# A hybrid decoder step on one core: the prompt's attention units run from the last query tile to the first

## The chip, the core and the metric

The kernel runs on one core of one Trainium2 chip. The metric is device time in microseconds: the median of three executions. The core has TensorE (PE, with its weight loads as PEld), VectorE (DVE), ScalarE (ACT), GpSimd (POOL) and SyncE (SP), each with a queue of its own in program order; semaphores join them.

## What is computed

Two layers of a hybrid decoder, for a prompt of 512 tokens and for 8 sampled requests of 4 tokens each with 2048 cached positions. All arrays are float32. The part around the change is the attention of each layer (8 heads of 64, two KV heads, so 4 groups `g` per KV head `h`). For each query the reference sums three branches, each weighted by a gate:

```python
s = jnp.einsum('bthgd,bchd->bthgc', q_c, kc) * scale          # compressed keys, one per 16 tokens
o_cmp = einsum(_masked_softmax(s, mc), vc)
...                                                            # 16 best blocks of 64 keys, rotary
o_slc = einsum(_masked_softmax(s, ms), gv)
...                                                            # the last 512 keys, rotary
o_win = einsum(_masked_softmax(s, mw), vw)
return gates[..., 0:1] * o_cmp + gates[..., 1:2] * o_slc + gates[..., 2:3] * o_win
```

The prompt has only 8 blocks of 64, so its selected branch takes every block up to the query, and its window of 512 reaches back to the start. Both branches are plain causal attention over different keys. Query tiles are independent of each other: any order gives the same outputs.

## The kernel before

The step is written by hand, engine by engine, with semaphores; nothing reorders it. A first build records which semaphore value stands for which event, a second one uses these values, so a wait follows its event wherever the event moves. A layer runs: normalisation, input projection, recurrence, compression of the cached keys, then the attention (346 to 556 us in layer 0), then the output projection and the feed-forward part, which fill PE.

**Query tiles and units.** The prompt's 512 queries are four tiles `t0` to `t3` of 128. Tile `i` sees `L = 128 (i + 1)` keys. `prompt_units` cuts the work into 22 units of at most 512 score columns for each KV head: a unit of tile 0 takes all 4 groups (4 x 128 columns for each head), one of tile 1 two groups (2 x 256), one of tile 2 one group (384), one of tile 3 one group (512). So there are 2 units of `t0`, 4 of `t1`, 8 of `t2`, 8 of `t3`, half of each for the selected keys (`s`) and half for the window keys (`w`).

**What a unit does**, step after step:

- step n, PE `scores(n)`: the products of the queries and keys into two PSUM banks (L377, output `ps<-ov`). DVE `p_max` (L1864): one masked maximum for each group and head, so 8 instructions of 128 columns in tile 0, 4 of 256 in tile 1, 2 of 384 or 512 after that. ACT `p_exp` (L1384): as many exponentials.
- step n + 1, DVE `p_weights` (L1874, L1875), POOL `weigh` (L1118): as many scalings by gate over sum.
- step n + 2, PE `turn` (L546): 8 transposes of 128 (6 in tile 2), copied out of PSUM by DVE (L1545) for head 0 and by ACT (L1396) for head 1.
- step n + 3, PE `values` (L558): 16 products (12 in tile 2) added up in bank 6, one bank for the tile's whole output.

**What a tile does once**, for the compressed keys: PE `cmp_scores` at its first unit's step, with DVE `cmp_shift` (L1886 to L1891) and an exponential; DVE `cmp_weights` (L1896 to L1900) one step later; PE `cmp_turn` (L577), a copy; and PE `cmp_values` (L586) at its fourth step, which opens bank 6 and so waits until DVE has copied the tile before out of it (`copy_o`, L1906).

**The sampled requests** lie between these on fixed steps: six groups k0 to k5 (the window of four requests or the selected blocks of two) that begin at `BASE = (0, 2, 6, 9, 11, 15)`. Each transposes keys on DVE (`keys`, L1918, two long instructions for a pair), then has `scores0` and `scores1` on PE (32x32 tiles of the array, `32*32` in the rows), `turn` (L680, L692), `values` (`ar,vc`), and for k2 and k5 `output` (L712 on PE, eight copies L1991 on DVE).

One table, `plan`, lists all of this by step (step 0 begins at 346.09 us in layer 0, step 21 at 543.41), and PE, DVE, ACT and POOL each walk through it in its order. PSUM banks are handed out in rotation by `take`: banks 0 to 3 in pairs (`two`) for scores of both kinds, banks 4, 5, 7 singly (`three`) for transposes and sampled sums. `take` lets PE wait until the last reader of a bank is done, so what is taken, and in which step, sets who waits for whom:

```python
b = banks[cyc[c] % len(banks)]
cyc[c] += 2 if kind == "two" else 1
for x in range(b, b + width):
    if x in S.last_use:
        for s, n_ in freed(("psum", S.last_use[x])):
            pe.wait_ge(s, n_)
```

After the last unit PE waits for `copy_o` of the last tile and starts the output projection (L377, `128x272`). In layer 0 POOL then clears `ov2` (half of it holds the compressed values `vbd` that `cmp_values` reads) and issues eight indirect loads for layer 1.

Of the kernel before, what the change touches and what calls it, by code (L numbers as in the profile page):

```python
# [33 lines left out]
NH, HD, NKV, GR = 8, 64, 2, 4  # L34
# [79 lines left out]
class Counts:  # L114
# [8 lines left out]
    def sem(self, name):  # L123
        if name not in self.sems:
            self.sems[name] = self.ctx.enter_context(self.nc.semaphore(name))
            self.count[name] = 0
        return self.sems[name]

    def up(self, name, key=None, frees=(), by=1):


        self.count[name] += by
        if key is not None:
            self.table[name, key] = self.count[name]
        for buffer in frees:
            self.read.setdefault(buffer, {})[name] = self.count[name]
        return by

    def now(self, name):
        return self.count[name]  # L140

    def after(self, name, key):

        return self.known.table[name, key] if self.known else 1
# [7 lines left out]
def hybrid_step(nc, I, O, known=None):  # L152
    ctx = ExitStack()
    with ctx:
        S = Counts(nc, ctx, known)
        sem, up, now, after, freed = S.sem, S.up, S.now, S.after, S.freed
# [143 lines left out]
        a_prior = {n: max(m for m in range(n) if a_slot(m) == a_slot(n)) for n in range(len(loads)) if any(a_slot(m) == a_slot(n) for m in range(n))}  # L300


        prompt_units = [(i, br, tuple(range(g, g + (4, 2, 1, 1)[i]))) for i in range(4) for br in "sw" for g in range(0, GR, (4, 2, 1, 1)[i])]
        NU = len(prompt_units)
        first_unit = [min(n for n, u in enumerate(prompt_units) if u[0] == i) for i in range(4)]
        last_unit = [max(n for n, u in enumerate(prompt_units) if u[0] == i) for i in range(4)]
# [47 lines left out]
        def _(pe):  # L354
# [103 lines left out]
            for t, (t0, m) in enumerate(TT):  # L458
                pe.wait_ge(sem(f"x_loaded{t}"), after(f"x_loaded{t}", 0))
                for half in range(2):  # L460
                    b = take(("x", t, half), "quad")
                    for k in range(4):
                        i = nc.tensor.transpose(pst[:, b, k * m:(k + 1) * m], xin[0:m, t, (4 * half + k) * P:(4 * half + k + 1) * P], ident[0:m, 0:m])
# [261 lines left out]
            for l in range(DEPTH):  # L725
# [41 lines left out]
                for v in range(2):  # L767
                    for s in range(16):
                        i = mm(pst[0:1, b, v * P:(v + 1) * P], par[:, P_PE + 16 * v + s:P_PE + 16 * v + s + 1], w1[:, v, s, :], s == 0, s == 15)
# [48 lines left out]
                for v in range(2):  # L818
                    i = mm(pst[:, b, v:v + 1], sm_row[:, v * P:(v + 1) * P], ones[0:1, 0:1], True, True)
# [8 lines left out]
                for G in range(2):  # L828
                    i = mm(pst[:, b, 24 * G:24 * G + 24], cst[0:NS, K_REP + G * P:K_REP + (G + 1) * P], gates[0:NS, 4, :], True, True)
# [5 lines left out]
                prompt_attention(l)  # L835
                pe.wait_ge(sem("y_ready"), after("y_ready", (l, RJ - 1)))
                pe.wait_ge(sem("oT_copied"), after("oT_copied", (l, "s", 1)))
                pe.wait_ge(sem("oT_copied"), after("oT_copied", (l, 3)))
                mix = lambda k: yT[:, k, :] if k < 4 else hT[:, k - 4, :]
                for h in range(2):  # L840
                    for j in range(KT):
# [205 lines left out]
        def _(po):  # L1047
# [48 lines left out]
            for l in range(DEPTH):  # L1096
# [28 lines left out]
                if l < DEPTH - 1:  # L1125
                    po.wait_ge(sem("comb_ready"), after("comb_ready", (l, 1)))
                    po.wait_ge(sem("summed_values"), after("summed_values", ((l, "pair", 1, 2), 0)))
                    nc.gpsimd.memset(ov2[:, :], 0.0).then_inc(sem("wbd_zeroed"), up("wbd_zeroed", l + 1))
                    po.wait_ge(sem("wbd_zeroed"), now("wbd_zeroed"))
                    cache((l + 1) * A0 + 1)  # L1130
# [60 lines left out]
        def _(ac):  # L1191
# [73 lines left out]
            for l in range(DEPTH):  # L1265
# [105 lines left out]
                def p_exp(n):  # L1371
                    i, br, gs = prompt_units[n]
                    L, b = (i + 1) * P, psk((l, n, "S"))
                    ac.wait_ge(sem("neg_max"), after("neg_max", (l, n)))
                    if n >= 4:
                        ac.wait_ge(sem("p_weighed"), after("p_weighed", (l, n - 4, 1)))
                    for h in range(2):
                        m = 2 * n + h
                        if m >= 6:
                            for s, n_ in freed(("p", l, m - 6)):  # L1380
                                ac.wait_ge(s, n_)
                        for x in range(len(gs)):
                            col, mc = l_cols(n) + len(gs) * h + x, m_cols(n) + len(gs) * h + x
                            act(p_slot(m)[:, x * L:(x + 1) * L], pst[:, b + h, x * L:(x + 1) * L], ACT.Exp, scale=-1.0, bias=sm[:, mc:mc + 1],  # L1384
                                accum_out=sm[:, col:col + 1]).then_inc(sem("p_exp"), up("p_exp", (l, n), frees=[("psum", (l, n, "S")), ("nm", l, n)]))
                    ac.wait_ge(sem("p_exp"), now("p_exp"))
# [12 lines left out]
                def sample_part(part, k, G, e):  # L1399
                    u = (l, "win", G) if e is None else (l, "pair", G, e)  # L1400

                    if part == "turn" and e is not None:
                        for s, n_ in freed(("pt", l, k - 1)):
                            ac.wait_ge(s, n_)
                        ac.wait_ge(sem("turned"), after("turned", (u, "pt", 1)))
                        act(probs[:, 512:1024], bank(psk((u, "pt", 1))), ACT.Copy).then_inc(sem("copied_a"), up("copied_a", (u, "pt", 1), frees=[("psum", (u, "pt", 1))]))
                        ac.wait_ge(sem("copied_a"), now("copied_a"))
                    elif part == "scores1":
                        ac.wait_ge(sem("neg_max"), after("neg_max", u))
                        if e is None:  # L1410
                            act(sW[:, 0:544], sW[:, 0:544], ACT.Exp, bias=sm[:, 88:89], accum_out=sm[:, 90:91]).then_inc(sem("p_exp"), up("p_exp", u))
                            ac.wait_ge(sem("p_exp"), now("p_exp"))
                        else:
                            r = slice(32 * e, 32 * e + 64)
                            act(sQ[r, :], sQ[r, :], ACT.Exp, scale=-1.0, bias=sm[r, 89:90], accum_out=sm[r, 92:93]).then_inc(sem("p_exp"), up("p_exp", u))
                            ac.wait_ge(sem("p_exp"), now("p_exp"))
# [6 lines left out]
                for who_, what, n in plan:  # L1423
                    if who_ == "sample":
                        sample_part(what, *n)
                    elif (who_, what) == ("tile", "scores"):
                        ac.wait_ge(sem("cmp_shifted"), after("cmp_shifted", (l, n)))
                        if n:
                            ac.wait_ge(sem("turned"), after("turned", (l, n - 1, "c")))
                        act(pc_p, pc_s, ACT.Exp).then_inc(sem("cmp_exp"), up("cmp_exp", (l, n)))  # L1430
                        ac.wait_ge(sem("cmp_exp"), now("cmp_exp"))
                    elif who_ != "prompt":
                        continue
                    elif what == "scores":
                        p_exp(n)
                    elif what == "turn":
                        p_copy(n)
# [671 lines left out]
```

## Time and profile before

| | |
|---|---|
| median of 3 runs | 2301.5 us (2299.12 to 2302.33) |
| the profiled execution's own time | 2298.58 us |
| its span, first to last instruction | 2296.8 us |
| mean granted TensorE clock | 0.952 |
| PE busy | 2165.2 us (94%) |
| DVE, ACT, POOL busy | 788.2, 444.7, 364.6 us |

Times in the rows count from the first instruction. The granted clock is a share of full speed: 1.0 is 2.4 GHz, 0.5 is 1.2 GHz. A busy PE is one with matmuls in flight, at either level.

### The profile page before, as it was taken

What the parts mean: (1) busy time and instruction counts of PE and PEld (TensorE: products, weight loads), DVE (VectorE), ACT (ScalarE), POOL (GpSimd) and SP (SyncE); (2) the same over time, 40 slices, a digit from 0 to 9 for tenths busy, and PEclk for the clock granted to TensorE, in tenths of its full rate; (3) what the DMA queues carried; (4) which work ended last, traced back from release to release, by engine and by line L of the source; (5) the groups of instructions that cost most, each with busy time, mean ns of one, the idle gap of its engine ahead of it and who ended that gap; (6) DMA issues with size and microseconds to landing.
All of it is one profiled execution on the core that took longest, in us unless ns stands there. A gap on an engine that the chain in (4) does not pass through costs nothing.

```text
span 2296.8 us, 30286 instructions
## 1 busy us (share of the span) xinstructions
PE 2165.2 (94%) x12250; PEld 1739.6 (76%) x12250; DVE 788.2 (34%) x1649; ACT 444.7 (19%) x1014; POOL 364.6 (16%) x486
## 2 busy tenths in 40 slices
PE   6999996878999999999999999788899999999997
PEld 5789884546888888888887988644578888888886
DVE  3455326563332022022345623456624211211214
ACT  2331013223211011011224111222332111100111
POOL 2000212425110000000200022133421000000002
PEclk8999996879999999999999999878899999999998
DMA  9204432342242222222131053322312222222211
GB/s 278 75 1 139 147 124 107 114 140 87 83 124 74 74 68 70 74 74 74 51 79 32 20 193 119 148 111 103 91 30 73 83 74 73 68 71 74 74 37 45
DMA packets 246634, 205.22 MB, mean 89 GB/s; under 512 B 26808, under 2 KB 232352, under 8 KB 244064
## 3 DMA queue, kind: packets, MB, share of 16 engines
q1 hardware_dynamic: 231680, 126.13, 19.4%
q0 software_dynamic: 14816, 77.15, 9.2%
q8 instruction: 98, 1.61, 0.3%
q14 instruction: 40, 0.33, 0.0%
HBM read 197.09 MB, written 14.48 MB: 92 GB/s over the span
## 4 chain that ended last, share of the span: by engine, by line
PE 85%; DVE 8%; issue 2%; ACT 2%; SPq 2%; POOL 0%; DMA 0%; DVEq 0%; ACTq 0%
PE ps L377 71%; PE ps L497 5%; PE ps L498 5%; PE ps L558 2%; DVE ar L1918 1%; PE ps L546 1%; DVE ov L1693 1%; DVE ps L1864 1%; ACT ov L1384 1%; SPq L925 1%; SPq L917 0%; DVE wr L1918 0%; DVE ov L1705 0%; PE ps L586 0%; DVE ts L1545 0%
## 5 line engine op out<-in xcount | busy, mean ns | idle before, releaser
L377 PE MATMUL ps<-hT,wr 128*128 128x272 f32 x2304 | 540.1, 395 | 7.6 <-DMA wr<-in_w_in 6.9
L377 PEld LDWEIGHTS ps<-hT,wr 128*128 128x128 f32 x2304 | 440.3, 191 | 100.2 <-DMA wr<-in_w_in 7.3
L377 PE MATMUL ps<-hT,ar 128*128 128x272 f32 x1792 | 417.2, 393 | 0.8 <-ACT ov L1316 0.6
L377 PEld LDWEIGHTS ps<-hT,ar 128*128 128x128 f32 x1792 | 340.1, 190 | 72.2 <-issue 2.4
L377 PE MATMUL ps<-ov,wr 128*128 128x272 f32 x1024 | 240.7, 392 | 0.0
L377 PEld LDWEIGHTS ps<-ov,wr 128*128 128x128 f32 x1024 | 193.9, 190 | 39.5
L2030 DVE TENSOR_SCALAR ov<-ov,par 128x560 f32<-128x560 f32 x48 | 27.4, 571 | 458.0 <-ACT ov L1479 437.7
L377 PE MATMUL ps<-ov,ar 128*128 128x272 f32 x768 | 180.1, 393 | 2.0 <-DVE hT L1906 2.0
L377 PEld LDWEIGHTS ps<-ov,ar 128*128 128x128 f32 x768 | 145.5, 190 | 32.1 <-issue 2.4
L497 PE MATMUL ps<-ar,w 128*128 128x256 f32 (+1 forms) x576 | 166.1, 370 | 0.0
L498 PE MATMUL ps<-ar,w 128*128 128x256 f32 (+1 forms) x576 | 164.7, 367 | 0.0
L1159 POOL COPY ov<-ov 128x2 f32<-128x2 f32 x48 | 9.1, 189 | 838.3 <-ACT ov L1479 838.3
L1476 ACT ACTIVATE ov<-ps 128x272 f32<-128x272 f32 x48 | 19.1, 398 | 566.8 <-PE ps L377 566.8
L1118 POOL TENSOR_SCALAR ov<-ov,sm 128x128 f32<-128x128 f32 (+3 forms) x92 | 94.9, 1045 | 175.0 <-DVE sm L1875 175.0
L498 PEld LDWEIGHTS ps<-ar,w 128*128 128x128 f32 x576 | 107.0, 190 | 13.2
L497 PEld LDWEIGHTS ps<-ar,w 128*128 128x128 f32 x576 | 105.3, 190 | 12.9 <-issue 0.8
L1081 POOL DMA_INDIRECT ar<-in_cache_cmp_kv,idi x64 | 60.9, 952 | 258.7 <-PE ps L377 124.9
L377 PE MATMUL ps<-ar,w 32*32 32x128 f32 (+1 forms) x896 | 93.7, 532 | 5.3 <-DVE ar L1918 5.3
L2039 DVE TENSOR_TENSOR ov<-ps,ov 128x544 f32<-128x544 f32 (+1 forms) x52 | 35.0, 680 | 179.8 <-PE ps L377 170.8
L1633 DVE STREAM_TRANSPOSE ar<-ar 128x2048 f32<-128x2048 f32 (+1 forms) x36 | 76.8, 2133 | 40.1 <-DMA ar<-in_cache_cmp_kv,idi 39.3
L1384 ACT ACTIVATE ov<-ps,sm 128x128 f32<-128x128 f32 (+3 forms) x92 | 45.9, 512 | 176.3 <-DVE sm L1864 174.5
L1561 DVE RECIPROCAL ps<-ps 128x272 f32<-128x272 f32 x16 | 29.9, 1866 | 144.6 <-ACT ps L1222 144.5
(314 smaller groups left out, 2243.5 us busy)
## 6 DMA issues: line engine op xcount, KB each, us to landing
wr<-in_ffn_w_in SPq DMA_DIRECT2D x53, 512.0 KB, 3.7
ar<-in_ffn_w_in SPq DMA_DIRECT2D x43, 512.0 KB, 3.7
wr<-in_ffn_w_down SPq DMA_DIRECT2D x27, 512.0 KB, 4.1
ar<-in_ffn_w_down SPq DMA_DIRECT2D x21, 512.0 KB, 4.1
ar<-in_cache_win_kv POOLq DMA_DIRECT2D x4, 2048.0 KB, 8.6
out_s_win<-in_cache_win_kv SPq DMA_DIRECT2D x16, 508.0 KB, 7.8
wr<-in_w_in SPq DMA_DIRECT2D x14, 512.0 KB, 3.6
ar<-in_w_in SPq DMA_DIRECT2D x12, 512.0 KB, 3.6
```

The costliest lines, as they stand in the source:

```text
L377: mm = lambda o, a, b, st, sp: nc.tensor.matmul(o, a, b, start=st, stop=sp)
L497: nc.tensor.matmul(oa, w1[:, v, sp, :], xa, start=first, stop=False, skip_group_check=True)
L498: i = nc.tensor.matmul(ob, w1[:, v, 8 + sp, :], xb, start=False, stop=sp == 7, skip_group_check=True)
L546: j = nc.tensor.transpose(pst[:, b, c * P:(c + 1) * P], p_slot(2 * n + h)[:, c * P:(c + 1) * P], ident)
L558: j = nc.tensor.matmul(pst[h * HD:(h + 1) * HD, b, g * P:(g + 1) * P], kvt[br][:, c, P + h * HD:P + (h + 1) * HD], tv(st[n, h])[:, k * P:( ...
L1081: po.indirect_dma_start(av(n)[:, c * 1024:(c + 1) * 1024], None, src, bass.IndirectOffsetOnAxis(ap=ixc, axis=0)).then_inc(sem(name), up(na ...
L1118: nc.gpsimd.tensor_scalar(pv, pv, sm[:, col:col + 1], None, ALU.mult).then_inc(sem("p_weighed"), up("p_weighed", (l, n, h)))
L1384: act(p_slot(m)[:, x * L:(x + 1) * L], pst[:, b + h, x * L:(x + 1) * L], ACT.Exp, scale=-1.0, bias=sm[:, mc:mc + 1], accum_out=sm[:, col:c ...
L1561: v(V.reciprocal(pst[:, b, 0:TH], pst[:, b, 0:TH]))
L1633: V.transpose(x[:, vv], x[:, vv]).then_inc(sem("chunks_turned"), up("chunks_turned", (u, vv)))
L2030: v(tsc(cF, gp[:, 0:560], cw(0), par[:, P_FCB + f:P_FCB + f + 1], ALU.mult, ALU.add))
L2039: tt(dst, src, gate, ALU.mult).then_inc(sem("act_ready"), up("act_ready", (l, f), frees=[("psum", (l, "u", f))]))
```

## The change

The units run over the tiles 3, 2, 1, 0 instead of 0, 1, 2, 3. What a tile does once moves with its first and last unit: `cmp_scores` stood at steps 0, 2, 6, 14 and stands at 0, 8, 16, 20. The sampled groups stay at their steps. Three waits follow the order: the exponential of the compressed scores waits for the tile that now runs before, PE waits for tile 0's `copy_o` ahead of the output projection, and POOL in layer 0 also waits for the last unit's `values` before it clears `ov2`. No instruction is added or removed on PE, ACT, DVE or POOL except this wait.

```diff
-        prompt_units = [(i, br, tuple(range(g, g + (4, 2, 1, 1)[i]))) for i in range(4) for br in "sw" for g in range(0, GR, (4, 2, 1, 1)[i])]
+        prompt_units = [(i, br, tuple(range(g, g + (4, 2, 1, 1)[i]))) for i in (3, 2, 1, 0) for br in "sw" for g in range(0, GR, (4, 2, 1, 1)[i])]
...
-                pe.wait_ge(sem("oT_copied"), after("oT_copied", (l, 3)))
+                pe.wait_ge(sem("oT_copied"), after("oT_copied", (l, 0)))
...
                     po.wait_ge(sem("summed_values"), after("summed_values", ((l, "pair", 1, 2), 0)))
+                    po.wait_ge(sem("summed_values"), after("summed_values", (l, NU - 1)))
                     nc.gpsimd.memset(ov2[:, :], 0.0).then_inc(sem("wbd_zeroed"), up("wbd_zeroed", l + 1))
...
-                        if n:
-                            ac.wait_ge(sem("turned"), after("turned", (l, n - 1, "c")))
+                        if n < 3:
+                            ac.wait_ge(sem("turned"), after("turned", (l, n + 1, "c")))
                         act(pc_p, pc_s, ACT.Exp).then_inc(sem("cmp_exp"), up("cmp_exp", (l, n)))
```

In the order of the built programs, L377 with `ps<-ov` is `scores`, L377 with `ps<-hT,ov` is `cmp_scores`; lines past L1126 stand one higher in the changed program. On PE, around steps 4 and 5, before:

```order
L377 MATMUL ps<-ov 128x256 x4
L546 MATMUL ps<-cst,hT 128x128 x8
L577 MATMUL ps<-cst,hT 128x128 x2
L692 MATMUL ps<-cst,w 128x64 x16
L695 MATMUL ps<-cst,w 32x64
L558 MATMUL ps<-ts,ov 64x128 x8
L377 MATMUL ps<-ov 128x256 x4
```

and now:

```order
L377 MATMUL ps<-ov 128x512 x2
L546 MATMUL ps<-cst,hT 128x128 x8
L692 MATMUL ps<-cst,w 128x64 x16
L695 MATMUL ps<-cst,w 32x64
L558 MATMUL ps<-ts,ov 64x128 x8
L377 MATMUL ps<-ov 128x512 x2
```

Tile 1's `cmp_turn` (L577) is gone from between the unit's transposes and the sampled ones (L692), and its `cmp_values` (L586) further down has gone from step 5. At the end of the attention, PE before, from the last unit's scores on:

```order
L377 MATMUL ps<-ov 128x512 x2
L546 MATMUL ps<-cst,ov 128x128 x8
L558 MATMUL ps<-ts,ov 64x128 x8
L546 MATMUL ps<-cst,hT 128x128 x8
L558 MATMUL ps<-ts,ov 64x128 x8
L546 MATMUL ps<-cst,ov 128x128 x8
L558 MATMUL ps<-ts,ov 64x128 x16
L377 MATMUL ps<-ov,ar 128x272 x4
```

and now:

```order
L377 MATMUL ps<-ov 128x128 x8
L546 MATMUL ps<-cst,ov 128x128 x8
L558 MATMUL ps<-ts,ov 64x128 x8
L546 MATMUL ps<-cst,hT 128x128 x8
L577 MATMUL ps<-cst,hT 128x128 x2
L558 MATMUL ps<-ts,ov 64x128 x8
L546 MATMUL ps<-cst,ov 128x128 x8
L586 MATMUL ps<-ts,ov 64x128 x8
L558 MATMUL ps<-ts,ov 64x128 x16
L377 MATMUL ps<-ov,ar 128x272 x4
```

Tile 0's `cmp_turn` and `cmp_values` now stand among the last transposes and ahead of the last `values`. POOL at the same place, before:

```order
L1118 TENSOR_SCALAR hT<-hT,sm 128x512 x2
L1118 TENSOR_SCALAR ov<-ov,sm 128x512 x4
L1118 TENSOR_SCALAR hT<-hT,sm 128x512 x2
L1118 TENSOR_SCALAR ov<-ov,sm 128x512 x2
L1128 MEMSET ov 128x1024
```

and now:

```order
L1118 TENSOR_SCALAR ov<-ov,sm 128x256 x4
L1118 TENSOR_SCALAR hT<-hT,sm 128x256 x4
L1118 TENSOR_SCALAR ov<-ov,sm 128x256 x8
L1118 TENSOR_SCALAR hT<-hT,sm 128x128 x8
L1118 TENSOR_SCALAR ov<-ov,sm 128x128 x8
L1129 MEMSET ov 128x1024
```

The last four units' scalings were eight instructions of 512 columns and are now eight of 256 and sixteen of 128.

## Rows read from the trace of the kernel before

**Rows 1.** The page, part 4: shares of the chain that ended last, by engine.

```profile
PE 85%; DVE 8%; issue 2%; ACT 2%; SPq 2%; POOL 0%; DMA 0%; DVEq 0%; ACTq 0%
```

**Rows 2.** Windows by step, layer 0: stretch, length, busy PE PEld DVE ACT POOL, PEclk, DMA.

```profile
397.30:405.97 8.67, 6.33 (x54) 5.03 (x52) 4.00 (x14) 5.22 (x12) 3.63 (x4) 0.76 0.46 195
...
415.12:428.81 13.69, 10.52 (x78) 5.34 (x76) 8.43 (x17) 2.25 (x6) 4.54 (x5) 0.76 0.81 306
...
500.37:510.85 10.48, 7.85 (x57) 3.23 (x55) 9.42 (x17) 1.94 (x5) 3.10 (x2) 0.84 0.81 234
...
543.41:556.46 13.05, 8.82 (x94) 6.28 (x93) 4.90 (x13) 5.81 (x12) 11.57 (x9) 1.00 0.06 13
...
sum 210.36, PE 167.03 PEld 105.00 DVE 126.15 ACT 63.60 POOL 77.51; mean PE 7.26 PEld 4.57 DVE 5.48 ACT 2.77 POOL 3.37
```

**Rows 3.** Timeline of PE: start, length, work, idle time ahead and its releaser.

```profile
354.41 0.80 PE L377 MATMUL ps<-hT,cst 128*128 128x127 f32 x2 [6.32 <-ACT ov L1384]
...
363.86 0.65 PE L377 MATMUL ps<-vc,ts 127*32 127x128 f32 x8 [4.25 <-DVE sm L1899]
...
377.67 1.12 PE L680 MATMUL ps<-cst,kcT 128*128 128x128 f32 x4 [5.11 <-DVE ts L1545]
...
421.04 0.58 PE L377 MATMUL ps<-wr,w 32*32 32x512 f32 x1 [3.17 <-ACT ov L1384]
...
504.93 4.51 PE L377 MATMUL ps<-ar,w 32*32 32x512 f32 x32 [2.63 <-DVE ar L1918]
```

**Rows 4.** Groups by form, 344 to 560 us: busy us, mean ns of one.

```profile
L1118 POOL TENSOR_SCALAR ov<-ov,sm 128x512 f32<-128x512 f32 x10 | 15.5, 1564 | 15.2 <-DVE sm L1875 15.2
...
L1118 POOL TENSOR_SCALAR ov<-ov,sm 128x256 f32<-128x256 f32 x8 | 7.3, 920 | 11.6 <-DVE sm L1875 11.6
...
L1118 POOL TENSOR_SCALAR ov<-ov,sm 128x128 f32<-128x128 f32 x16 | 9.8, 627 | 25.3 <-DVE sm L1875 25.3
...
L1864 DVE CUSTOM_DVE_ANT_0 ps<-ps,w 128x512 f32<-128x512 f32 x16 | 10.9, 711 | 12.4 <-PE ps L377 10.2 <-issue 2.1
...
L1864 DVE CUSTOM_DVE_ANT_0 ps<-ps,w 128x128 f32<-128x128 f32 x16 | 4.1, 325 | 1.1 <-PE ps L377 1.0
...
L1384 ACT ACTIVATE ov<-ps,sm 128x128 f32<-128x128 f32 x16 | 5.6, 378 | 11.4 <-DVE sm L1864 11.4
...
L586 PE MATMUL ps<-ts,ov 128*64 128x128 f32 x64 | 5.3, 316 | 0.0
```

**Rows 5.** Timeline of layer 0's attention, POOL and DVE side by side.

```profile
361.90 4.90 POOL L1118 TENSOR_SCALAR ov<-ov,sm 128x128 f32<-128x128 f32 x8 [16.67 <-DVE sm L1875]
...
363.01 0.42 DVE L1900 TENSOR_TENSOR hT<-hT,sm 128x256 f32<-128x256 f32 x1
```

**Rows 6.** Timeline of the end of layer 0's attention, POOL, DVE and PE.

```profile
538.58 3.10 POOL L1118 TENSOR_SCALAR ov<-ov,sm 128x512 f32<-128x512 f32 x2 [3.95 <-DVE sm L1875]
...
549.65 3.11 POOL L1118 TENSOR_SCALAR ov<-ov,sm 128x512 f32<-128x512 f32 x2
...
555.56 0.69 DVE L1906 COPY hT<-ps 128x512 f32<-128x512 f32 x1 [2.72 <-PE ps L558]
...
556.46 2.07 PE L377 MATMUL ps<-ov,ar 128*128 128x272 f32 x8 [1.01 <-DVE hT L1906]
...
568.76 0.76 POOL L1135 TENSOR_TENSOR ov<-ov 128x272 f32<-128x272 f32 x1 [2.96 <-ACT ov L1448]
```

**Rows 7.** Windows of 4 us in layer 0's attention.

```profile
418.00:422.00 4.00, 0.96 (x12) 0.43 (x16) 3.73 (x12) 1.35 (x5) 1.86 (x3) 1.00 1.06 420
...
422.00:426.00 4.00, 4.00 (x28) 1.12 (x20) 0.53 (x1) 0.90 (x2) 1.77 (x2) 0.53 1.04 444
...
546.00:550.00 4.00, 2.46 (x26) 1.90 (x27) 2.12 (x8) 2.04 (x5) 3.42 (x3) 1.00 0.01 2
```

**Rows 8.** Timeline of PE: two blocks of `values`.

```profile
404.06 1.97 PE L558 MATMUL ps<-ts,ov 128*64 128x128 f32 x16
...
550.38 1.09 PE L558 MATMUL ps<-ts,ov 128*64 128x128 f32 x16
```

## The prediction

> **What bounds the kernel now.** The page's chain comes first: of what ended last, 85% lies on PE and 8% on DVE [rows 1]. Outside the attention PE is simply full; the change doesn't touch that. I cut layer 0's attention into the steps of the plan. Over its 210.36 us PE is busy for 167.03, so 43.3 us are waits, and it isn't full at the end either: the last 13.05 us hold 8.82 of PE and 11.57 of POOL [rows 2]. PE's timeline then names the waits: 6.32, 4.25 and 5.11 us in steps 0, 1 and 2, 3.17 in step 6, 2.63 in step 15 [rows 3]. At the end the chain runs through POOL: four units of 3.1 us each, the first at 538.58 and the last at 549.65, then the last products, DVE's copy of the tile, and the output projection at 556.46 [rows 6]. So the attention has two kinds of limit: PE and DVE waiting on each other at the start and in the middle, a drain through POOL at the end.
>
> The second thing to see is PE's clock. It is 1.0 while PE waits in 418 to 422 and 0.53 just after, where PE is full again [rows 7]; the same 16 products take 1.97 us at the low level (1.2 GHz) and 1.09 at the high one [rows 8]. A wait is paid twice when the clock falls on it.
>
> **The change part by part.** Nothing is added; work moves between steps. What one unit costs, by the busy column of [rows 4]: on DVE (L1864) 10.9 / 8 = 1.36 us for a unit of 512 columns and 4.1 / 2 = 2.05 for one of tile 0; on ACT 5.6 / 2 = 2.8 for one of tile 0 and about half for one of 512 columns (estimate: two instructions for eight, four times as wide); on POOL 15.5 / 5 = 3.1, 7.3 / 2 = 3.65 for tile 1, 9.8 / 2 = 4.9 for tile 0. Tile 0 is small in arithmetic and dearest in instructions, and it moves from the start to the drain. Per tile, PE's `cmp_values` is 5.3 / 4 = 1.3 us; the four operations of `cmp_shift` I put at 1.6 us (estimate: each about the 0.42 us of its neighbour [rows 5], one shorter, with gaps), `cmp_weights` at 1.7.
>
> I go through layer 0 by step and sum the lead over before; "estimate" holds for every sum here.
>
> - Steps 0 to 2. PE's first wait ends with `p_exp(0)`: DVE gives 0.7 less, ACT 1.4 less, part of it parallel: -1.4. The second ends behind `p_max(1)`: -0.6 more. The third ends on the copy of the first transposes, which stood behind `p_max(2)` and tile 1's `cmp_shift`: -1.7 more. Less 0.2 for the wider copy behind it, about -3.5 of 15.7 us of idle.
> - Step 4, with 2.34 us of idle and a clock of 0.76 [rows 2]. Tile 1's `cmp_turn` no longer takes a bank of the three, so the first sampled transposes don't wait for DVE's copy: -2.4. Step 5 loses `cmp_values` and runs at the high level from its start: -2.0. Lead 7.9.
> - Step 6. PE's 3.17 us end on `p_exp(6)`, since `cmp_scores` takes a pair of banks and `scores0` of k2 gets the pair of this very step's unit. Now it gets an older pair and waits only for DVE's keys: -1.8. The block itself took 5.9 us, with the clock falling 1.2 us into it; behind a shorter wait I take the case of step 15, where the block took 4.51 after 2.63 us of idle [rows 3]: -1.4. Lead 11.1.
> - Steps 7 to 9: units of 512 for 384, tile 2's `cmp_scores` at step 8 in the shadow of a wait, `cmp_values` gone from step 9: 0 together.
> - Steps 10 to 13: DVE is full there with two key transposes and gets tile 3's `copy_o` (0.69 [rows 6]) and a 0.46 copy: +1.1. `cmp_values` of tile 2 now stands at the low level: +1.9. Of that low stretch 0.9 is given back in step 12. Lead 9.0.
> - Steps 14 and 15: tile 3's `cmp_shift` stood ahead of k5's keys on DVE, which end PE's wait of 2.63: -1.6. Step 16: `cmp_scores` of tile 1 comes in and `scores1` of k5 now gets the pair of `scores(16)`, so waits for its exponentials: +1.6. Lead 9.0.
> - The drain. Steps 17 to 19 take over tile 1's one-time work: step 20 begins 1.9 later, measured against an unchanged step 17: 1.3 and 0.4 of PE's and DVE's 1.7 and 1.6, half of it hidden. From there one chain has no slack: `scores(20)` 1.1, `p_max` 2.05, `p_exp` 2.8, then `scores(21)` 1.1, because with `cmp_scores(0)` between them unit 21 gets unit 20's banks and must wait for its exponentials; `p_max` 2.05, weights 0.35, POOL 4.9 and 4.9, four transposes 0.65, three blocks of products at 1.1 (tile 0's `cmp_values` is the third), copy 0.7, and 1.1 for nine handovers: 25.0. Before, step 20 began together with POOL's unit 18, and from there to the projection it was 556.46 - 538.58 = 17.9 [rows 6]. So +7.1 + 1.9 = +9.0. Lead 0.
> - The clock in the drain. By the same chain PE now waits once for about 3 us, while POOL begins unit 20, and then for 1.8 (estimates). Before, the level was 1.0 through the drain, whose waits were short [rows 7], and it fell after the waits of 3.17 and 2.63 [rows 2, 3]. I take a fall. The last three blocks then cost 0.9 more each [rows 8], and transposes and the projection's first products 0.4: +3.0.
>
> Sum: +3.0 us a layer; the second layer runs the same plan, so +6.0. The profiled execution has 2298.58 us of its own time, 2.9 below the median of the three; on the median I add the same: **2307.5 us**.
>
> POOL's clearing of `ov2` and the eight loads behind it are costed at nothing: they end some 3 us later into the projection (the clearing no longer overlaps the last products and the copy), and POOL's sums of squares there wait for ACT, the second for 2.96 us [rows 6], so a late first one is caught up before PE asks for the last. Without that cover it would be up to 3 us in layer 0.
>
> Here a rule on POOL and DVE speaks against the change. Eight scalings of tile 0 took 4.90 us with DVE's L1900 inside them, an operation with two inputs, which took its plain 0.42 us [rows 5]; eight times the mean of 0.627 with overlap gives the same 4.9 [rows 4]. The Trainium skill (SBUF — State Buffer, section "Who interferes with whom") says that a DVE instruction with two SBUF inputs and a GpSimd instruction that reads SBUF exclude each other for a whole instruction. By the rule tile 0's `cmp_weights`, now beside POOL's last scalings, would hold POOL for up to two operations, 0.6 to 0.9 us a layer, and the sum would be some 2309; by the row nothing is added. I go by the row.
>
> **The rivals.**
>
> *Faster: the waits that are left are too short for the clock to fall on.* In step 6 the block then takes 3.5 instead of 4.5 us and some 4.6 us at the low level behind it take half: -3.3; in the drain the 3.0 are not paid. That is -3.3 a layer, 2295; it decides from 5.3 us of clock given back in a layer on: 3.0 to break even and 2.3 to be measured. For it: the cause of the fall at 422 was a wait of 3.17 us and it shrinks to about 2. Against: in step 15 it fell inside the same block after 2.63 us [rows 2, 3]. Chance 0.18.
>
> *No change.* The drain's clock holds and step 6 is as I said: 0 a layer; 2301.5. Or the steps average out because PE's total of work is the same. Against: the chain of the drain is longer by instructions, not by averages. Chance 0.32.
>
> *The drain alone as forecast*, +2.5 to +5 a layer: 2306.5 to 2311. Chance 0.32.
>
> *Slower still.* The fall that I cancel in step 4 comes nonetheless (+2.8), the drain's low level lasts through the projection's first 4 us (+1.5): +7.3 a layer, 2316. For it: each wait that I call gone is judged from bank order, and a missed one only costs. Chance 0.18.
>
> **How the numbers follow.** The predicted time is that of the third case. The ends are -3.3 and +7.3 a layer, 2295 and 2316; a missed wait of 2 us a layer widens the upper end to 2320, and a fifth of the first case lies below the lower, which I set at 2294. The case's own range is 2304 to 2312. A measurement tells 0.2%, 4.6 us, from no change: faster 0.18, same 0.32, slower 0.50.
>
> **What would show it.** Right: in the new trace `scores(21)` starts only after the exponentials of unit 20, POOL is busy in four units of 3.65, 3.65, 4.9, 4.9 us at the end, step 20 to the projection takes about 25 us at high level; step 6 begins about 8 us earlier than 415.12, step 15 about 10 us earlier than 500.37 [rows 2]; the wait at 421.04 is below 2.2 us. Wrong: a clock of 1.0 through the drain (then 2301), a clock of 1.0 through steps 6 and 7, or a lead at step 15 under 7 us.

## The result and the profile after

| | before | after |
|---|---|---|
| median | 2301.32 us (8 runs, 2299.12 to 2302.90) | 2317.86 us (8 runs, 2308.08 to 2322.44) |
| ratio | | 1.0065, 95% interval 1.0048 to 1.0082 |
| profiled execution, its span | 2298.58, 2296.8 us | 2318.58, 2316.8 us |
| granted clock | 0.952 | 0.947 |

The kernel is slower by 16.5 us on the medians. The profiled execution is 20.0 us slower, and all of it lies in the two attentions: 210.4 us became 220.5 in layer 0 and 220.8 in layer 1, and from the end of the second attention to the end of the program both kernels take 621.0 us. The executions of the changed kernel spread over 14.4 us, those of the kernel before over 3.8.

The chain on the changed kernel's page hardly moved [rows 1]:

```profile
PE 84%; DVE 9%; issue 2%; SPq 2%; ACT 2%; POOL 1%; DMA 0%; DVEq 0%; ACTq 0%
```

Windows by step of the changed kernel, layer 0, the columns of [rows 2]: steps 4, 6, 15, 16 and 17, then step 21 to the projection, then the whole attention:

```profile
392.61:398.69 6.08, 4.75 (x47) 3.25 (x46) 3.33 (x9) 4.74 (x8) 2.90 (x2) 1.00 0.60 255
405.75:418.80 13.05, 10.85 (x62) 4.52 (x60) 7.93 (x13) 2.04 (x5) 4.31 (x4) 0.68 0.82 323
490.03:502.03 12.00, 9.16 (x57) 3.64 (x55) 7.64 (x12) 1.73 (x5) 2.47 (x2) 0.74 0.80 230
502.03:516.79 14.76, 13.81 (x81) 7.17 (x79) 6.15 (x23) 2.84 (x10) 2.47 (x2) 0.50 0.47 135
516.79:526.16 9.37, 6.52 (x46) 4.87 (x44) 5.29 (x21) 5.14 (x12) 3.63 (x4) 0.68 0.00 0
547.00:565.97 18.97, 13.35 (x122) 11.13 (x123) 8.18 (x31) 7.09 (x23) 11.42 (x19) 0.73 0.01 2
345.49:565.97 220.48, 176.00 (x1731) 107.98 (x1732) 126.25 (x374) 63.59 (x173) 75.54 (x71) 0.74 0.26 96
```

Two windows of the kernel before, step 16 and the whole attention, which the rows ahead don't hold in this form:

```profile
510.85:519.38 8.53, 8.53 (x65) 3.98 (x63) 3.74 (x13) 2.04 (x5) 3.10 (x2) 0.79 1.10 264
346.09:556.46 210.37, 167.04 (x1731) 105.01 (x1732) 126.15 (x374) 63.60 (x173) 77.51 (x73) 0.78 0.29 101
```

The last row of each says what kind of loss it is. PE executes the same 1731 instructions, and its idle time is 44.5 us after 43.3: waits moved from the start to the steps behind step 14, and their sum hardly grew. Its busy time grew by 9.0 us, from 167.0 to 176.0, while DVE and ACT are as busy as before. Instructions that are the same and last longer are instructions at the lower clock, and the mean granted clock of the attention fell from 0.78 to 0.74. Nine of the ten microseconds are clock.

Where: step 16 took 8.53 us before and 14.76 after, at a clock of 0.50 through and through. The changed kernel's timeline of PE, in the columns of [rows 3], shows the waits of steps 0, 1, 2 and 15, the second half of k5's scores in step 16, and unit 21's scores:

```profile
352.48 0.76 PE L377 MATMUL ps<-hT,cst 128*128 128x127 f32 x2 [4.99 <-DVE hT L1794]
361.24 0.66 PE L377 MATMUL ps<-vc,ts 127*32 127x128 f32 x8 [3.59 <-DVE sm L1900]
373.20 1.12 PE L680 MATMUL ps<-cst,kcT 128*128 128x128 f32 x4 [4.82 <-DVE ts L1546]
...
494.60 6.02 PE L377 MATMUL ps<-ar,w 32*32 32x512 f32 x32 [2.84 <-DVE ar L1919]
508.08 7.05 PE L377 MATMUL ps<-ar,w 32*32 32x512 f32 x32 [0.95 <-ACT ov L1385]
...
547.00 2.08 PE L377 MATMUL ps<-ov 64*128 64x128 f32 x16 [2.18 <-ACT hT L1385]
```

The block of 508.08 is `scores1` of k5. It lasted 3.64 us before (514.82) and 7.05 now. The level fell inside `scores0` after the wait of 2.84 and did not rise again until about 519.6; the low stretch is as long, some 23.9 us, in layer 1. In the kernel before it also fell inside `scores0`, at about 507.6, but was back by 514.5, after 6.8 us and ahead of the second block. In its layer 1 it fell already in the wait, was back after 10.2 us, and there the first block ran low throughout:

```profile
1624.34 7.05 PE L377 MATMUL ps<-ar,w 32*32 32x512 f32 x32 [2.63 <-DVE ar L1918]
```

Four of the changed kernel's windows of 4 us, as in [rows 7]:

```profile
494.00:498.00 4.00, 3.40 (x24) 1.25 (x28) 2.48 (x8) 1.73 (x5) 1.89 (x2) 0.71 0.85 248
498.00:502.00 4.00, 4.00 (x27) 1.45 (x19) 1.20 (x3) 0.00 (x0) 0.58 (x1) 0.50 0.79 226
...
510.00:514.00 4.00, 4.00 (x22) 0.88 (x16) 0.00 (x0) 0.00 (x0) 0.00 (x0) 0.50 0.06 18
514.00:518.00 4.00, 4.00 (x30) 2.38 (x24) 1.68 (x7) 0.85 (x1) 0.00 (x0) 0.50 0.00 0
```

The drain, POOL's timeline [rows 6], units 18 to 21:

```profile
539.39 3.63 POOL L1118 TENSOR_SCALAR ov<-ov,sm 128x256 f32<-128x256 f32 x4 [5.24 <-DVE sm L1876]
544.38 3.63 POOL L1118 TENSOR_SCALAR ov<-ov,sm 128x256 f32<-128x256 f32 x4 [1.35 <-DVE sm L1876]
551.85 4.90 POOL L1118 TENSOR_SCALAR hT<-hT,sm 128x128 f32<-128x128 f32 x8 [3.85 <-DVE sm L1876]
556.74 4.67 POOL L1118 TENSOR_SCALAR ov<-ov,sm 128x128 f32<-128x128 f32 x8
```

Four units of 3.63, 3.63, 4.90 and 4.67, with a gap of 3.85 ahead of unit 20. Step 20 to the projection takes 565.97 - 540.07 = 25.9 us, before 17.8.

### The profile page after: what moved, and what is told of

It is laid out like the page before. It is cut to its first block, busy times and chain, and to the rows that moved or that the text cites. A ratio compares the mean times of both kernels' runs of the same rounds, so it can differ in the third digit from the quotient of the medians.

```text
span 2316.8 us, 30286 instructions
## 1 busy us (share of the span) xinstructions
PE 2183.4 (94%) x12250; PEld 1747.6 (75%) x12250; DVE 789.0 (34%) x1649; ACT 445.0 (19%) x1014; POOL 365.2 (16%) x486
## 4 chain that ended last, share of the span: by engine, by line
PE 84%; DVE 9%; issue 2%; SPq 2%; ACT 2%; POOL 1%; DMA 0%; DVEq 0%; ACTq 0%
PE ps L377 71%; PE ps L497 5%; PE ps L498 5%; DVE ar L1919 1%; PE ps L558 1%; DVE ps L1865 1%; DVE ov L1694 1%; SPq L925 1%; PE ps L546 1%; DVE ts L1546 0%; POOL hT L1118 0%; POOL ov L1118 0%; DVE wr L1919 0%; PE ps L586 0%; DVE ov L1706 0%
## 5 line engine op out<-in xcount | busy, mean ns | idle before, releaser
L377 PE MATMUL ps<-hT,wr 128*128 128x272 f32 x2304 | 539.2, 394 | 8.5 <-DMA wr<-in_w_in 7.9
L377 PEld LDWEIGHTS ps<-hT,wr 128*128 128x128 f32 x2304 | 439.7, 191 | 100.8 <-DMA wr<-in_w_in 8.3
L377 PE MATMUL ps<-hT,ar 128*128 128x272 f32 x1792 | 417.2, 393 | 0.8 <-ACT ov L1317 0.6
L377 PEld LDWEIGHTS ps<-hT,ar 128*128 128x128 f32 x1792 | 340.1, 190 | 72.2 <-issue 2.4
L377 PE MATMUL ps<-ov,wr 128*128 128x272 f32 x1024 | 240.7, 392 | 0.0
L377 PEld LDWEIGHTS ps<-ov,wr 128*128 128x128 f32 x1024 | 193.9, 190 | 39.5
L377 PE MATMUL ps<-ov,ar 128*128 128x272 f32 x768 | 180.1, 393 | 2.0 <-DVE hT L1907 2.0
L377 PEld LDWEIGHTS ps<-ov,ar 128*128 128x128 f32 x768 | 145.5, 190 | 32.1 <-issue 2.5
L1118 POOL TENSOR_SCALAR ov<-ov,sm 128x512 f32<-128x512 f32 (+3 forms) x84 | 93.1, 1121 | 181.3 <-DVE sm L1876 181.3
L497 PEld LDWEIGHTS ps<-ar,w 128*128 128x128 f32 x576 | 105.3, 190 | 12.9 <-issue 0.8
L377 PE MATMUL ps<-ar,w 32*32 32x128 f32 (+1 forms) x896 | 102.4, 571 | 7.6 <-DVE ar L1919 5.7
L377 PE MATMUL ps<-ov 128*32 128x32 f32 (+5 forms) x352 | 75.8, 528 | 6.4 <-ACT hT L1385 4.4
L1385 ACT ACTIVATE ov<-ps,sm 128x512 f32<-128x512 f32 (+3 forms) x84 | 44.4, 539 | 187.7 <-DVE sm L1865 176.8
```

Of the source, the lines that this page charges most:

```text
L377: mm = lambda o, a, b, st, sp: nc.tensor.matmul(o, a, b, start=st, stop=sp)
L497: nc.tensor.matmul(oa, w1[:, v, sp, :], xa, start=first, stop=False, skip_group_check=True)
L1118: nc.gpsimd.tensor_scalar(pv, pv, sm[:, col:col + 1], None, ALU.mult).then_inc(sem("p_weighed"), up("p_weighed", (l, n, h)))
```

## The experiments

All ran beside the kernel before; "before" is its median in that company. The fillers are 16 (or 13) products of the identity with itself. They go into the two banks that the sampled block has just claimed and is about to overwrite with its own first products, so they stand behind PE's wait for the banks and ahead of its wait for the keys, and change no output.

**Filling the wait of step 15** (fill5):

```diff
+                    if k in (5,) and half in (0,):
+                        for x in range(16):
+                            mm(pst[:, b + x % 2, 0:P], ident, ident, True, True)
                     for n in ns:
                         pe.wait_ge(sem("keys_turned"), after("keys_turned", n))
```

> The changed kernel, with 16 products of 128x128 on the identity issued into the banks that scores0 of k5 has just claimed, ahead of PE's wait for its keys in step 15 (their result is overwritten by the block). PE waits there 2.84 us and its clock falls inside the block that follows; scores0 and scores1 of k5 then take 5.99 and 7.05 us at the low level. Theory A (the wait is what drops the level): PE is busy for about 2 of these 2.84 us, the level holds or falls for a shorter time, the blocks take 3.5 to 4.5 us each and steps 15 to 17 lose 5 to 8 us a layer less: 2302 to 2308. Theory B (the blocks of 32x32 products themselves bring the low level, whatever stands before them): both blocks stay at 6 to 7 us, 2315 to 2321.

Measured: 2304.75 us (2300.45 to 2307.83), before 2300.24, ratio 1.0021 (1.0012 to 1.0030). Theory A by the time and by the first block; the second block does not fit it. Its windows of steps 15 and 16, layer 0, and its timeline of PE:

```profile
487.54:497.13 9.59, 9.59 (x88) 6.09 (x87) 6.93 (x10) 1.72 (x5) 2.46 (x2) 1.00 0.79 225
497.13:509.65 12.52, 10.25 (x80) 5.11 (x78) 6.85 (x25) 2.84 (x10) 2.46 (x2) 0.76 0.73 207
```

```profile
489.09 3.74 PE L377 MATMUL ps<-cst 128*128 128x128 f32 x32
492.76 3.64 PE L377 MATMUL ps<-ar,w 32*32 32x512 f32 x32
...
502.23 5.76 PE L377 MATMUL ps<-ar,w 32*32 32x512 f32 x32 [2.27 <-ACT ov L1388]
```

`scores0` runs at the high level, step 15 takes 9.59 us for 12.00. But PE is now early at `scores1`, and there the wait for unit 16's exponentials shows its full size, 2.27 us for 0.95, and the level falls on that one. So step 16 still takes 12.5, and the second block 5.76 us and not the 3.5 to 4.5 expected. Two waits, and only the first was filled.

**Taking away the bank wait of step 16** (early1), and that of the drain (early0). The plan's rows for one tile are issued in the other order:

```diff
+            for i in (1,):          # early0: (0,)
+                if n == first_unit[i]:
+                    plan.append(("tile", "scores", i))
             if 0 <= n < NU:
                 plan.append(("prompt", "scores", n))
```

(and left out behind it). Which pair of banks a taker gets goes by rotation, so whoever comes third in a step gets the pair of the first.

> The changed kernel, with tile 1's cmp_scores ahead of scores(16) and not behind it: scores1 of k5 gets the banks of cmp_scores and no longer waits for the exponentials of unit 16. Everything else stays. Theory A (steps 16 and 17 are lost to the clock that fell in step 15; the bank wait is short because PE comes late): the 0.95 us go, both blocks stay at 6 to 7 us, 2315 to 2318. Theory B (the bank wait between the two blocks is what keeps the level low): the second block takes under 5 us and 3 us or more a layer are gained, 2306 to 2312.

Measured: 2308.82 us (2304.05 to 2317.62), before 2299.71, ratio 1.0045 (1.0028 to 1.0061). The time lies where B wanted it, the trace says A: PE has no idle time at all in step 16, and is at 0.50 for all of it.

```profile
505.38:517.55 12.17, 12.17 (x64) 4.99 (x64) 5.40 (x20) 2.84 (x10) 2.47 (x2) 0.50 0.72 142
```

```profile
508.84 7.05 PE L380 MATMUL ps<-ar,w 32*32 32x512 f32 x32
```

`cmp_scores` of tile 1 now stands ahead of `scores(16)`, where the windows cut, so it counts to step 15 and not to 16. Steps 15 to 17 together take 35.1 and 34.6 us in its two layers for 36.1 and 36.1: 2.6 of the 9.0 us. The rest of the median I can't place fully; a part is the level in step 6 (below), since this profiled execution, at 2310.63, has that fall in layer 0 and not in layer 1.

> The changed kernel, with tile 0's cmp_scores ahead of scores(20) and not behind it, so that unit 21 gets the banks of cmp_scores and not those of unit 20. Theory A (the drain is stretched by scores(21) waiting for unit 20's exponentials): scores(21) starts about 4 us earlier, its 2.18 us wait is gone, POOL's last unit starts when the one before it ends (it does nearly so already, 0.0 us of idle), so that the drain shortens by no more than 1 to 2 us a layer and by its clock: 2312 to 2316. Theory B (POOL's two units of 4.9 us are the chain, the bank is not): 2317 to 2319, unchanged. Both say that step 20 to the projection stays above 22 us.

Measured: 2312.65 us (2306.74 to 2313.44), before 2300.24, ratio 1.0054 (1.0037 to 1.0070). Theory A. POOL's units 19, 20 and 21 now follow each other without a gap:

```profile
545.18 3.63 POOL L1121 TENSOR_SCALAR ov<-ov,sm 128x256 f32<-128x256 f32 x4 [3.12 <-DVE sm L1879]
548.78 4.81 POOL L1121 TENSOR_SCALAR hT<-hT,sm 128x128 f32<-128x128 f32 x8
553.57 4.68 POOL L1121 TENSOR_SCALAR ov<-ov,sm 128x128 f32<-128x128 f32 x8
```

Step 19 to the projection takes 28.5 us for 30.0. The bank is worth 1.5 us in layer 0 and 2.2 in layer 1; what is left of the drain is POOL's 4.8 and 4.7.

**Both bank waits and the filler** (both): the two diffs above, tiles (0, 1).

> The changed kernel with the 16 products that fill PE's wait in step 15 and with cmp_scores of tiles 1 and 0 ahead of their units' scores, so that neither scores1 of k5 nor scores(21) waits for exponentials. Theory A (clock and bank are two prices that add): the wait of 2.27 us that the filled kernel shows before scores1 of k5 goes and the block falls from 5.76 to 3.64 us; with the 5 us of the drain's variant, 2290 to 2298, at or below the kernel before. Theory B (DVE and POOL bound steps 16 to 21, PE only waits elsewhere): 2299 to 2304.

Measured: 2292.8 us (2291.23 to 2293.96), before 2299.71, ratio 0.9970 (0.9959 to 0.9981). Theory A. Steps 15 and 16:

```profile
489.38:499.92 10.54, 10.54 (x105) 7.04 (x103) 7.73 (x13) 1.72 (x5) 2.46 (x2) 1.00 0.89 218
499.92:506.34 6.42, 6.42 (x66) 3.05 (x64) 4.70 (x18) 2.84 (x10) 2.46 (x2) 1.00 1.22 238
```

Step 16 takes 6.42 us, and the level is 1.00. The three pieces together are worth 25.1 us. Alone they gave 13.1 (fill5), 9.0 (early1) and 5.2 (early0), so by these medians they do no more than add; but the medians also hold the falls of step 6 (below), which come and go. In the trace filler and bank wait of step 16 need each other: steps 15 and 16 of layer 0 last 26.8 us together, 22.1 with the filler, 25.9 with the other bank, 17.0 with both.

**The same filler in the kernel before** (bfill5): the first diff on the old kernel.

> The kernel before, with the same 16 products in PE's wait of 2.63 us in step 15. It prices the low level there in the kernel before: 507.6 to 514.2 at about 0.50. Theory A (what the change lost in steps 15 to 17 is that its low stretch is longer, 496 to 519 against 507.6 to 514.2): here only 2 to 4 us a layer are to be had, 2293 to 2297. Theory B (the fall costs both kernels the same 5 us a layer, and the change's loss is something else): 2288 to 2292.

Measured: 2293.2 us (2289.83 to 2293.96), before 2299.71, ratio 0.9968 (0.9955 to 0.9981). Theory A: 6.5 us, 3.3 a layer. Steps 15 and 16:

```profile
502.30:512.11 9.81, 9.81 (x88) 6.10 (x87) 8.73 (x15) 1.94 (x5) 3.11 (x2) 1.00 0.81 236
512.11:518.97 6.86, 6.86 (x65) 3.06 (x63) 4.44 (x15) 2.04 (x5) 3.11 (x2) 1.00 0.89 253
```

The two layers of the profile give 3.8 and 2.8. With the same filler in both, the reversed order is still some 11 us the slower (2304.75 against 2293.2); with its two bank waits gone as well it takes 2292.8. So what the reversal gains at the start it gives back in the drain, and what it lost beyond that is the clock in steps 15 to 17 and the two bank waits. That is an account of the loss and not a fair race of the two orders: the old order's own bank wait, 3.17 us in step 6, was not freed in any run.

**Which small tile stands last** (o3201): the order in `prompt_units` is (3, 2, 0, 1), and the waits that name the tile before or the last tile follow it, as in all the orders below.

```diff
-        prompt_units = [... for i in (3, 2, 1, 0) for br in "sw" ...]
+        ORDER = (3, 2, 0, 1)
+        prompt_units = [... for i in ORDER for br in "sw" ...]
```

> The changed kernel with the tiles in the order 3, 2, 0, 1: only the last two are exchanged, so the drain has tile 1's units (POOL 3.65 us each instead of 4.9). Theory A (the drain costs by the number of small instructions of its last units): POOL's last two units take 2.5 us less and the exponentials 0.3 less, step 20 to the projection 25.9 becomes some 22.5, and 3 us a layer are gained: 2311 to 2313. Theory B (what is lost is lost in step 16 and 17, by the clock, and the drain has slack): 2315 to 2319. Both leave steps 0 to 15 as they are.

Measured: 2318.92 us (2312.87 to 2321.19), before 2300.24, ratio 1.0085 (1.0068 to 1.0101). B's number, but not B's reason. The drain did shorten: step 20 to the projection takes 565.08 - 544.56 = 20.5 us for 25.9, more than A asked. Yet tile 0's units now stand at steps 16 and 17, whose eight exponentials a unit are what `scores1` of k5 waits for:

```profile
509.10 7.05 PE L378 MATMUL ps<-ar,w 32*32 32x512 f32 x32 [3.79 <-ACT ov L1386]
```

3.79 us for 0.95, and steps 16 and 18 last 15.8 and 12.9 us for 14.8 and 9.8. The dear tile costs about the same at both places.

**Small tiles in the middle** (o3012): ORDER = (3, 0, 1, 2).

> The changed kernel with the tiles in the order 3, 0, 1, 2: steps 0 to 7 as in the changed kernel, the small tiles in the middle, tile 2 in the drain. Theory A (the lead of 8.8 us at step 6 is real and the drain gives it away): the drain is again some 18 us, the middle gives back 2 to 4 us a layer because DVE is full there, and the kernel is faster than before: 2287 to 2296. Theory B (what starts early is caught by DVE in steps 8 to 14 in any case, so the early lead is only borrowed): 2300 to 2306.

Measured: 2294.7 us (2293.27 to 2299.48), before 2300.24, ratio 0.9981 (0.9972 to 0.9990). The time is A's, but the middle gives back more than its 2 to 4 us. At step 10 layer 0 is 11.1 us ahead of the kernel before, at step 12 only 3.0, at step 15 1.6, at the projection 5.0: the drain, now with tile 2, is 14.9 us for 17.8. In layer 1, where the level fell in step 6, the lead is 6.9 at step 10, -1.8 at step 12 and 0.1 at the projection. The windows of steps 10 and 11, layer 0, show where the lead goes:

```profile
442.47:451.90 9.43, 6.90 (x125) 5.64 (x123) 7.47 (x29) 2.94 (x10) 7.68 (x12) 0.86 0.72 273
451.90:473.14 21.24, 13.87 (x87) 7.01 (x85) 12.10 (x27) 3.37 (x11) 3.62 (x4) 0.66 0.19 78
```

DVE is busy for 19.6 of 30.7 us; in the kernel before the two steps took 22.5 us with 14.0 of DVE. PE's busy time grew with it, 20.8 us for 15.1; which of the two sets the length of these steps, no run isolates. So most of the early lead is lost again when the small tiles stand there; in the changed kernel, which has them later, the two steps take 25.0 us and the lead lasts to step 15.

**Both fillers on that order** (o3012f: 13 products each for k2 and k5; o3012f5: k5 alone).

> The order 3, 0, 1, 2 (2294.7 us) with 13 products of the same kind in each of PE's waits for the keys of k2 (2.21 us) and k5 (2.41 us). Theory A: k5's first block falls from 6.22 to about 3.64 us in both layers and k2's fall, seen in layer 1 of that run (13.2 us for step 6 against 8.9), cannot come: 4 to 6 us a layer less where both fell, 2284 to 2290. Theory B (DVE bounds these steps, a faster PE waits for it one step later): 2292 to 2295.

> The order 3, 0, 1, 2 with 13 products in the wait for k5's keys alone. With both fills step 5 took 8.7 us and step 6 9.6, without any 7.6 and 8.9 where the level held. Theory A (k5's fill gives 6 us a layer, k2's costs about what it gives): 2281 to 2286, the same as with both. Theory B (k2's fill is what holds step 6): 2286 to 2290.

Measured: 2283.79 us (2278.18 to 2288.53), ratio 0.9925 (0.9912 to 0.9937), and 2282.62 us (2277.38 to 2287.41), ratio 0.9919 (0.9907 to 0.9932). The first is 0.2 us below the range of its theory A, the second within its own. The two can't be told apart by their intervals; they are the fastest kernels of this study, o3012f5 0.8% under the kernel before and 0.5% under the old order with its filler. k2's filler costs what it gives.

**The fall of step 6** (fill2, and bfill25 for the kernel before): 13 products in the wait for k2's keys.

> The changed kernel, with 13 products of 128x128 in PE's wait of 2.20 us for the keys of k2 in step 6; nothing else. In the profiles of the reversed orders so far step 6 took either 13.1 us (the level falls in k2's block) or 8.9 us (it does not), in no fixed pattern. Theory A (this is what makes the changed kernel's times spread over 14 us, and a short wait there is the cause): the fall doesn't come in either layer, step 6 takes 9 to 10 us, the runs lie closer together and the median falls by 3 to 8 us: 2310 to 2315. Theory B (the level falls anyway, one step earlier or later): 2316 to 2319, with the same spread.

Measured: 2312.67 us (2307.66 to 2314.06), before 2301.34, ratio 1.0048 (1.0035 to 1.0061). Theory A, though layer 0 has a low stretch in steps 4 and 5 instead (9.0 us for step 5, 7.1 in layer 1). Step 6 takes 9.6 us in both layers:

```profile
409.06:418.63 9.57, 9.57 (x88) 5.86 (x86) 7.35 (x12) 2.04 (x5) 4.30 (x4) 1.00 0.90 353
```

The runs spread over 6.4 us, not 14.4, with five runs against eight. In the unfilled reversed kernels (the changed one, fill5, early0, early1, both, o3201) steps 6 and 7 together took 20.7 to 20.8 us where the level fell in k2's block and 15.8 where it held. It fell in 7 of these 12 layers, and both cases stand in one execution of fill5, early1 and o3201. Two of the five layers where it held (layer 0 of fill5 and of early0) had a low stretch in steps 4 and 5 instead, which took 14.6 us there for 13.1, so that 3 of the 5 us are left at step 8. An execution can therefore have 3 to 6 us twice, once or not at all; that would be 6 to 11 of the 14.4 us of spread.

> The kernel before with 13 products in PE's waits for the keys of k2 and of k5. The k5 one alone gave 2293.2 us. Theory A (the fall at 422 is a second price of the same kind): step 6 falls from 13.7 to 9 or 10 us, 3 to 4 us a layer less, 2285 to 2288, so that the order 3, 0, 1, 2 with the same products (2283.8) has little over it but its start and is 1 to 4 us faster. Theory B (the wait at 421.04 is a bank's, and PE can't begin the products before it ends): 2292 to 2296.

Measured: 2293.39 us (2291.15 to 2302.47), before 2301.34, ratio 0.9972 (0.9961 to 0.9983). Theory B. The filler can't begin, since PE still waits for the bank:

```profile
417.72 4.60 PE L377 MATMUL ps<-cst 128*128 128x128 f32 x26 [3.22 <-ACT ov L1387]
```

Behind it the block runs high, in 3.64 us, but step 6 of layer 0 takes 15.1 us for 13.7 and step 7 6.6 for 8.3.

**Tile 0 one place later** (o3102f): ORDER = (3, 1, 0, 2), both fillers.

> The order 3, 1, 0, 2 with both fills: tile 1's units at steps 8 to 11 and tile 0's at 12 and 13, so that tile 0's small instructions lie where k4 is turned and not where k3's keys and scores are. Theory A (steps 8 to 13 are bound by DVE's sum of work, wherever the small tile lies): 2282 to 2286, as 3, 0, 1, 2. Theory B (tile 0's units at steps 8 and 9 coincide with k2's copies and cost extra there): 2 us a layer less, 2278 to 2281.

Measured: 2299.74 us (2291.59 to 2308.51), before 2301.34, ratio 0.9990 (0.9975 to 1.0004). Both theories missed, by 14 us or more. Its step 12 begins tile 0, and in the same step stands `scores1` of k4:

```profile
467.83:483.46 15.63, 13.50 (x134) 7.03 (x132) 7.05 (x33) 4.03 (x19) 4.62 (x5) 0.70 0.36 134
```

```profile
474.32 1.02 PE L378 MATMUL ps<-ar,w 32*32 32x512 f32 x1 [2.13 <-ACT ov L1389]
```

Scores of the unit, scores of the tile, scores of k4: the third taker gets the banks of the first and waits for eight exponentials, then the whole block (7.06 us) and the transposes behind it run at the low level. It is step 16 of the changed kernel again, four steps earlier.

## Why the prediction came out as it did

The sign was right, +6.0 us forecast and +16.5 measured on the medians (8.3 a layer; 10.1 in layer 0 of the profiled pair). By its own steps, as lead over the kernel before and counted from the attention's start, in layer 0 where nothing else is said:

- **Steps 0 to 5: right.** PE's three waits are 4.99, 3.59 and 4.82 for 6.32, 4.25 and 5.11 [rows 3]; I had forecast 3.5 us in all to the end of step 2 and measured 3.7 at step 3. Step 4 is 6.1 us at a clock of 1.00 for 8.7 at 0.76 [rows 2]. Lead at step 6: 7.9 forecast, 8.8 measured.
- **Step 6: mechanism right, size wrong.** The bank wait went and DVE's keys took its place; bfill25 shows in the old order that the bank was the wait. But the new wait is 2.20 us, so 1.0 less and not 1.8, and the level fell 0.3 us into the block, which took 6.86 us for the 4.5 forecast. So 0.6 us came for the 3.2 forecast. I had taken the 4.51 from layer 0; in layer 1 of the same trace the same block, behind the same wait of 2.63, took 7.05. Where the level doesn't fall, 4 to 5 us come. That is this half of my rival "faster", and it holds in some executions and not in others.
- **Steps 7 to 14: the sum right by luck.** Lead at step 15: 9.7 us, forecast between 9 and 10.6. But it was 9.4 at step 7 for 11.1, and the 2.1 us that I let steps 10 to 13 cost did not stay: the lead sank from 9.3 at step 10 to 6.8 at step 12 and was 9.3 again at step 14. The two errors cancel.
- **Steps 15 to 17: this is the step that failed.** I had written "-1.6" for steps 14 and 15 and "+1.6" for step 16. PE's wait for k5's keys did not shrink (2.84 for 2.63), and step 15 lost 1.5. The keys stand on DVE right behind an operation of k4 that waits for PE's products. DVE's timeline before, then now:

```profile
499.75 0.34 DVE L1977 SCALAR_TENSOR_TENSOR hT<-ps,sm,hT 64x128 f32<-64x128 f32 x1 [0.60 <-PE ps L377]
500.13 4.66 DVE L1918 STREAM_TRANSPOSE ar<-ar 128x2048 f32<-128x2048 f32 x2
...
489.42 0.34 DVE L1978 SCALAR_TENSOR_TENSOR hT<-ps,sm,hT 64x128 f32<-64x128 f32 x1 [3.03 <-PE ps L377]
489.79 4.66 DVE L1919 STREAM_TRANSPOSE ar<-ar 128x2048 f32<-128x2048 f32 x2
```

Tile 3's `cmp_shift` had lain in the shadow of that wait for PE: without it DVE waits 3.03 us there for 0.60, and the keys start no earlier after PE's products. Step 16 cost 6.2 us, not 1.6. I had priced the bank wait by its idle time and at the high level, next to a wait on which I knew the level to fall. The lead at step 17 is 2.0 us, not 9.0. In layer 1 step 15 gained 1.0, since the kernel before ran its first block low there, step 16 cost 7.3, and the lead at step 17 is 3.3. fill5, early1 and both show that it is the clock, on two waits of which each hides the other.
- **The drain: mechanism right, two terms wrong that cancel.** From step 17 to the projection 12.1 us were lost and 12.0 forecast. `scores(21)` waits for unit 20's exponentials (2.18 us), POOL's units last what I had said, and the level is low from about 546.9 to 550.3 and from 553.7 to 560.5. But it is back ahead of the last products, so that they and the projection run high. Step 20 to the projection is 25.9 us for the 25.0 forecast and 3.0 for the clock: the clock term measured about 1. Steps 17 to 19 cost 4.0 and not 1.9. They begin at the low level, but that is the smaller part: in `both`, where step 16 is high throughout, they take 23.3 us as in the changed kernel, 1.1 of it tile 0's `cmp_scores` moved in, so about 1 is the level. What the rest waits for stays open.
- **`ov2`'s clearing and the loads behind it at nothing: right.** The program behind the attentions takes 621.0 us in both.
- **The rule against the row: each in part.** Eight scalings of unit 20, with DVE's two-input operation beside them, took 4.90 us, as in [rows 5], and unit 21's, with none, 4.67. The difference lies in one instruction, as the shortest, median and longest of the eight show, in ns, unit 20's ahead of unit 21's:

```profile
L1118 POOL TENSOR_SCALAR hT<-hT,sm x8: 599/602/836, 551.9 to 556.2; 128x128 f32<-128x128 f32 x8
L1118 POOL TENSOR_SCALAR ov<-ov,sm x8: 598/600/601, 556.7 to 560.8; 128x128 f32<-128x128 f32 x8
```

The scaling of 0.836 us is the one beside DVE's operation, which took its plain 0.43. In the kernel before it is one of 0.817 us, so the 4.90 of [rows 5] already held the price that I had read out of it. The Trainium skill's rule (SBUF — State Buffer, "Who interferes with whom"), that the two contend, agrees with these rows; the 0.6 to 0.9 us that I had worked out from it measured 0.2.

My rivals were too small on the slow side for the same reason: none of them was a fall in the middle. The third case and the "slower still" case each had the drain as the place of the clock's price. That 2317.9 us lies between the 2316 of "slower still" and my upper end of 2320 is luck: its fall in step 4 did not come (the clock there is 1.00), nor did its low level in the projection.

**Open.** Why the level stays low through step 16 in the changed kernel, with PE fully busy (early1), and is back after 6.8 and 10.2 us in the kernel before. In the 14 profiles here 107 blocks of 32x32 products were at the low level at some point. 97 of them ended at the low one; the ten others began low and rose within their first 0.4 us. Those that were low throughout took 7.04 to 7.14 us for 3.64. Such products alone don't explain it: between the two blocks of k5 the changed kernel stayed low for 7.5 us (early1 for 6.6), while the kernel before rose 5.0 and 2.6 us after the first block. Whether they keep the level low, or when the fall comes, no run isolates. The Trainium skill (TensorE: Matmul & The Clock Gate, section "What's actually happening") says that activity releases the throttle; here 12.17 us of a fully busy PE did not release it.

## What to carry to other kernels

Compare busy time for the same instructions: if it grows and the granted clock falls, that part of the loss is clock, and waits no longer tell its size. Price a wait of 2 to 3 us on PE together with what runs behind it, and ask where the next one stands; taking one away exposes the next. In a rotation of buffers, look for the step in which one more taker comes in: the third taker inherits the first one's consumer. And a filler in a wait that can't be removed is a cheap measurement, and here also a gain of 0.3 to 0.6% (bfill5, fill5).

## What the runs showed of the hardware

PE's clock fell behind waits of 2 to 3 us, but not each time: behind the 2.20 us of step 6 in 7 of 12 layers of the unfilled reversed kernels, behind the 2.84 us of step 15 in all 10 where it was not filled. With the wait for k5's keys filled, `scores0` of k5 took 3.63 or 3.64 us in all 14 layers of the seven kernels filled there. Low stretches were much longer than the waits: 23.9 us behind 2.84 us in both layers of the changed kernel, 6.8 and 10.2 us behind 2.63 in the kernel before. A scaling on POOL beside a DVE operation with two SBUF inputs took 0.82 and 0.84 us for 0.60 in the two profiles, the DVE operation its plain 0.42 to 0.43.
